# Gate-table store on another queue, later gathers, and a first expert step without output products

## The edit

The last gate table is stored from ScalarE's queue at the end of the pair stage, and SyncE stores only the four before it. GpSimd waits for `kept` before its first gather. TensorE's first step leaves out `outputs`, so the clearing of the buffers and its semaphore go, and so do VectorE's first five sums. The gathered rows ride on steps 1 to 60 instead of 0 to 59. ScalarE still loads the normed rows (`load_normed`) from its own queue after its first cast.

```diff
--- before.py
+++ after.py
@@ -1125,17 +1125,16 @@
         halved = [Count(sem(f"g_halved{i}"), 1) for i in range(DEEP)]
         summed = [Count(sem(f"g_summed{i}"), 1) for i in range(DEEP)]
         copied = [Count(sem(f"g_copied{i}"), 1) for i in range(DEEP)]
+        table = lambda b: g_dram[:, :, b * P:(b + 1) * P].rearrange("a c t -> c a t")
         block = ctx.enter_context(nc.Block())
 
         @block.sync
         def _(sp):
             sp.dma_start(iota[:, :], io["iota"]).then_inc(iota_in, 16)
-            for b in range(blocks):
+            for b in range(blocks - 1):
                 for i in range(DEEP):
                     copied[i].wait(sp, (b + 1) * PER_BLOCK // DEEP)
-                sp.dma_start(g_dram[:, :, b * P:(b + 1) * P].rearrange("a c t -> c a t"),
-                             whole[b % 2][:, :, :]).then_inc(
-                                 stored[b % 2] if b < blocks - 1 else kept, 16)
+                sp.dma_start(table(b), whole[b % 2][:, :, :]).then_inc(stored[b % 2], 16)
             for i in range(2):
                 sp.wait_ge(stored[i], 16 * ((blocks - i) // 2))
 
@@ -1239,6 +1238,9 @@
                 if q + AHEAD < DEEP:
                     seconds(step, m, q + AHEAD)
                 copy_out(blocks - 1, ROUNDS - 1, m, q)
+            for q in range(DEEP):
+                copied[q].wait(act, blocks * ROUNDS)
+            act.dma_start(table(blocks - 1), whole[last_whole][:, :, :]).then_inc(kept, 16)
 
 
 def expert_stage(nc, io, ident, x1_dram, xn_dram, g_dram, xt_hi, xt_lo, expert, gate, blocks, out, kept):
@@ -1308,7 +1310,7 @@
 
         row_in = [sem(f"x_row_in{i}") for i in range(RING)]
         names = ("rows_set gelu_g weighed ss_done eps_done ln_done rstd_done out_done fg_in "
-                 "xg_in xng_in xo_in u_ready cleared").split()
+                 "xg_in xng_in xo_in u_ready").split()
         e = {n: sem("x_" + n) for n in names}
         read = Count(sem("x_read"), RING)
         adds, stored = Count(sem("x_adds"), 2), Count(sem("x_stored"), 1)
@@ -1370,6 +1372,7 @@
                 nc.gpsimd.indirect_dma_start(
                     buf[:, :], None, table, bass.IndirectOffsetOnAxis(ap=index, axis=0)).then_inc(arrived, 16)
 
+            pool.wait_ge(kept, 16)
             with pool.Fori(0, BODIES) as body:
                 for half in range(2):
                     for row in range(4 * TOPK):
@@ -1409,12 +1412,11 @@
 
                 par = 1 - turn
                 if 0 in blocks_of:
-                    pe.wait_ge(e["cleared"], 8)
                     for j in range(2):
                         slo_done[j].wait(pe, v)
                         uplo_done[j].wait(pe, v)
                 for tb in blocks_of:
-                    adds.wait(pe, v * DENSE + (tb - 1))
+                    adds.wait(pe, v * DENSE + (tb - 1 - DENSE))
                     tok = slice(tb * P, (tb + 1) * P)
                     for half in range(2):
                         d = slice(half * 512, half * 512 + 512)
@@ -1429,15 +1431,22 @@
             for j in range(2):
                 t_done[j].give(pe)
             turn_down(0, 0, 0)
-            with pe.Fori(0, WINDOWS // 2) as pair:
+
+            def window(w, turn, first=False):
+                turn_down(w, 1, w + 1)
+                activations(w, 0)
+                if not first:
+                    outputs(w, 1 - turn, EARLY)
+                turn_down(w + 1, 0, w + 1)
+                activations(w, 1)
+                if not first:
+                    outputs(w, 1 - turn, LATE)
+
+            window(0, 0, first=True)
+            window(1, 1)
+            with pe.Fori(1, WINDOWS // 2) as pair:
                 for turn in range(2):
-                    w = pair * 2 + turn
-                    turn_down(w, 1, w + 1)
-                    activations(w, 0)
-                    outputs(w, 1 - turn, EARLY)
-                    turn_down(w + 1, 0, w + 1)
-                    activations(w, 1)
-                    outputs(w, 1 - turn, LATE)
+                    window(pair * 2 + turn, turn)
             outputs(WINDOWS, 1, EARLY + LATE)
 
         @block.scalar
@@ -1518,19 +1527,21 @@
             stored.give(act)
             split_down(0, 0)
             load_normed(0)
+            window(0, 0)
             for body in range(BODIES):
                 for i in range(2 * HALF):
+                    w = 1 + body * (2 * HALF) + i
                     b, first = body // (NH // 4), body % (NH // 4) == 0 and i == 0
                     g = body * 4 + i // HALF * 2 + i % HALF // 3
-                    window(body * (2 * HALF) + i, i % 2, {1: "early", 3: "late"}.get(i % HALF), g,
+                    window(w, w % 2, {1: "early", 3: "late"}.get(i % HALF), g,
                            b - 1 if first and b > 0 else None)
                     if g == (b + 1) * NH - 1 and i % HALF == 3 and b + 1 < blocks:
                         load_normed(b + 1)
-            for w in range(BODIES * 2 * HALF, WINDOWS):
-                window(w, w % 2, ended=blocks - 1 if w == BODIES * 2 * HALF else None)
+            for w in range(1 + BODIES * 2 * HALF, WINDOWS):
+                window(w, w % 2, ended=blocks - 1 if w == 1 + BODIES * 2 * HALF else None)
 
             for t in range(DENSE):
-                adds.wait(act, DENSE * WINDOWS + t + 1)
+                adds.wait(act, DENSE * (WINDOWS - 1) + t + 1)
                 last = A.activation(ring[t][:, :], xo[:, t, :], ACT.Square, accum_out=ssd[:, 0, t:t + 1])
             last.then_inc(e["ss_done"], 1)
             act.wait_ge(e["eps_done"], blocks + 1)
@@ -1588,9 +1599,11 @@
                                 ALU.subtract).then_inc(slo_done[j].sem, 1)
 
             def add_out(v, tb, par):
+                if v == 0:
+                    return
                 if tb == 0:
                     dve.wait_ge(e["xo_in"], 16)
-                dve.wait_ge(e["u_ready"], v * DENSE + (tb + 1))
+                dve.wait_ge(e["u_ready"], (v - 1) * DENSE + (tb + 1))
                 V.tensor_tensor(xo[:, tb, :], OB[(par + tb) % 2][:, :], xo[:, tb, :], ALU.add).then_inc(adds.sem, 1)
 
             def window(w, turn, rows=(), ended=None):
@@ -1606,11 +1619,6 @@
                 some(3)
                 low_part(w, turn, 0)
                 some(2)
-                if w == 0:
-                    dve.wait_ge(kept, 16)
-                    for j in range(2):
-                        for t in (s_hi[1][j], s_lo[1][j], up_hi[1][j], up_lo[1][j]):
-                            V.memset(t[:, :].bitcast(F32), 0.0).then_inc(e["cleared"], 1)
                 by_gate(w, 0)
                 if ended is not None:
                     mean(ended + 1)
@@ -1670,16 +1678,18 @@
             set_rows(0, 0)
             set_rows(1, 1)
             split_down(0, 0)
+            window(0, 0)
             for body in range(BODIES):
                 for i in range(2 * HALF):
+                    w = 1 + body * (2 * HALF) + i
                     b, opens = body // (NH // 4), body % (NH // 4) == 0 and i == 0
                     g = body * 4 + i // HALF * 2
                     first, end = FIRST[i % HALF], FIRST[i % HALF + 1]
-                    window(body * (2 * HALF) + i, i % 2, [
+                    window(w, w % 2, [
                         lambda n=n: gathered_row(b, g + n // (2 * TOPK), n // (2 * TOPK), n % (2 * TOPK))
                         for n in range(first, end)], b - 1 if opens and b > 0 else None)
-            for w in range(BODIES * 2 * HALF, WINDOWS):
-                window(w, w % 2, ended=blocks - 1 if w == BODIES * 2 * HALF else None)
+            for w in range(1 + BODIES * 2 * HALF, WINDOWS):
+                window(w, w % 2, ended=blocks - 1 if w == 1 + BODIES * 2 * HALF else None)
             for tb in range(DENSE):
                 add_out(WINDOWS, tb, 0)
             dve.wait_ge(e["ss_done"], blocks + 1)
```

## What the kernel has to compute

```python
# expert (T, 128) indices and gates (T, 128) come from the product-key router
def block(args):                      # 128 tokens at a time
    xi, ei, gi = args
    u = jnp.take(down, ei, axis=0)    # down, up: (16384, 1024)
    act = jax.nn.gelu(jnp.einsum('td,ted->te', xi, u), approximate=False)
    vv = jnp.take(up, ei, axis=0)
    return jnp.einsum('te,ted->td', gi * act, vv)
...
x = x + peer(rms_norm(x, norm2_g), peer_wq, peer_keys, peer_down, peer_up)
return rms_norm(x, final_g)
```

## Baseline

| | us |
|---|---|
| time, median of 3 (3256.04 to 3257.64) | 3257.55 |
| the profiled execution: time | 3253.45 |
| its span | 3251.6 |
| TensorE (PE) busy in the span | 3023.9 (93%) |
| VectorE (DVE) busy | 2661.4 (82%) |
| GpSimd (POOL) busy | 993.8 (31%) |
| step 0, first chunk's activations on PE | 1320.49 to 1328.94 |
| step 0, second chunk's activations begin | 1346.67 |
| gate rows (`gw`), 320 KB: issue to landing, median of 128 | 6.2 |

### One profiled run, no edit

One profiled execution on the slowest core, in us unless ns is written; L12 is line 12 of the kernel. 1 busy time (PEld: TensorE's weight loads), 2 busy tenths in 40 slices (PEclk: granted clock), 3 DMA queues, 4 the chain that ended last, 5 costly groups with the idle time before them and its releaser, 6 DMA issues.

```text
span 3251.6 us, 49970 instructions
## 1 busy us (share of the span) xinstructions
PE 3023.9 (93%) x18363; PEld 2646.6 (81%) x18363; DVE 2661.4 (82%) x5006; ACT 902.4 (28%) x1364; POOL 993.8 (31%) x825
## 2 busy tenths in 40 slices
PE   7999999899992875699999999999999999999998
PEld 5776777678782775699999999999999999999997
DVE  3565556278989995699999999999999999999954
ACT  3222332213221774122222222222222222222222
POOL 0000000000000000355555555555555555555500
PEclk9999999899996887799999999999999999999999
DMA  6000014101100376898898989898988998899931
GB/s 225 20 19 26 19 52 174 52 27 52 40 26 2 103 206 215 301 324 318 309 336 309 331 321 339 315 331 311 331 312 322 336 327 316 327 321 319 321 110 66
DMA packets 282900, 692.04 MB, mean 213 GB/s; under 512 B 26664, under 2 KB 111916, under 8 KB 282800
## 3 DMA queue, kind: packets, MB, share of 16 engines
q0 software_dynamic: 112896, 411.09, 36.2%
q1 hardware_dynamic: 167888, 272.60, 23.6%
q10 hardware_dynamic: 2016, 7.34, 0.6%
HBM read 632.23 MB, written 58.72 MB: 212 GB/s over the span
## 4 chain that ended last, share of the span: by engine, by line
PE 55%; DVE 3%; DMA 1%; issue 1%; ACT 0%; DVEq 0%; PEldq 0%
PE pj L1404 26%; PE ob L1424 26%; PE tr L1394 3%; DVE xg L1567 1%; DMA raw<-in_peer_down 1%; DVE xo L1594 1%; DVE dt_lo L1572 0%; DMA xng<-xn_scratch 0%; DVE ring L1560 0%; DVE xo L1689 0%; DVE s_lo L1587 0%; DVE pr L1578 0%; DVE up_lo L1613 0%; DVE up_hi L1613 0%; DVE up_lo L1582 0%
## 5 line engine op out<-in xcount | busy, mean ns | idle before, releaser
L1370 POOL DMA_INDIRECT ring<-in_peer_down,rows x384 | 476.0, 1240 | 834.4 <-issue 418.1
L1370 POOL DMA_INDIRECT ring<-in_peer_up,rows x384 | 484.2, 1261 | 344.8 <-DVE xg L1567 159.0
L1424 PE MATMUL ob<-up_hi,s_hi 128*128 128x512 f32 x1300 | 509.0, 392 | 9.7 <-DVE up_lo L1613 8.6
L1567 DVE SCALAR_TENSOR_TENSOR xg<-ring,weight,xg 128x1024 f32<-128x1024 f32 x384 | 493.7, 1286 | 20.9 <-DVE xg L1567 0.9
L1424 PE MATMUL ob<-up_lo,s_hi 128*128 128x512 f32 x1300 | 507.3, 390 | 0.0
L1424 PE MATMUL ob<-up_hi,s_lo 128*128 128x512 f32 x1300 | 506.9, 390 | 0.0
L1404 PE MATMUL pj<-xt_hi,dt_hi 128*128 128x320 f32 x2048 | 477.4, 314 | 0.0
L1404 PE MATMUL pj<-xt_lo,dt_hi 128*128 128x320 f32 x2048 | 466.5, 309 | 0.0
L1404 PE MATMUL pj<-xt_hi,dt_lo 128*128 128x320 f32 x2048 | 466.5, 309 | 0.0
L1560 DVE SCALAR_TENSOR_TENSOR ring<-ring,xng 128x1024 f32<-128x1024 f32 x384 | 454.4, 1218 | 0.3 <-DMA xng<-xn_scratch 0.3
L1594 DVE TENSOR_TENSOR xo<-ob,xo 128x1024 f32<-128x1024 f32 x325 | 395.3, 1219 | 42.9 <-PE ob L1424 42.3
(11 more groups left out here) (273 smaller groups left out, 3937.9 us busy)
## 6 DMA issues: line engine op xcount, KB each, us to landing
raw<-in_peer_down SPq DMA_DIRECT2D x129, 512.0 KB, 9.5
upr<-in_peer_up SPq DMA_DIRECT2D x128, 512.0 KB, 7.7
gate_scratch<-whole SPq DMA_DIRECT2D x5, 8192.0 KB, 30.3
gw<-gate_scratch SPq DMA_DIRECT2D x128, 320.0 KB, 6.2
weights<-in_w_in SPq DMA_DIRECT2D x7, 2048.0 KB, 15.3
weights<-in_peer_wq SPq DMA_DIRECT2D x4, 2048.0 KB, 7.9
ring<-in_peer_down,rows POOLq DMA_INDIRECT x384, 7.2
ring<-in_peer_up,rows POOLq DMA_INDIRECT x384, 7.2
```

The costliest lines, as they stand in the source:

```text
L1370: nc.gpsimd.indirect_dma_start(buf[:, :], None, table, bass.IndirectOffsetOnAxis(ap=index, axis=0)).then_inc(arrived, 16)
L1424: last = mm(OB[(par + tb) % 2][:, d], a[turn][j][:, tok], u[turn][j][:, d], start=(n == 0), stop=(n == 5))
L1567: V.scalar_tensor_tensor(xg[:, :], slot, weight[:, k:k + 1], xg[:, :], ALU.mult, ALU.add).then_inc(read.sem, 1)
```

## A guess before measuring

Bound by one chain at the joint of two stages: store, then first weights in the same queue. Step two 42 us earlier, 3 us and some for late gathers given back, written as 3257.5 - 40 = 3218 us, range 3207 to 3232.

## On the chip

The edit saved 0.61% of the run time.

With the change the kernel takes 3238.32 us, against 3257.6 us before: 0.9939 of the time, interval 0.9927 to 0.9951, or 19.3 us less. The forecast was 3218 us with a range from 3207 to 3232, so half of the forecast gain is missing. The profiled execution took 3234.2 us, 19.2 us less than the profiled one of before.

The account below looks back on a forecast made before the run.

Parts of the forecast that it names:

- the weights pass beside the store: At the joint of two stages, the first expert weights no longer queue behind the 39.7 us store; table there near 1308.5.
- a share for 2 MB of weights: Time added to the store's 30.3 us for weights loaded beside it: 4.7 us.
- The price of the gathers: Eight early gathers (4 MB) beside the store before the change were taken to cost it 9.4 us.
- the wait for cleared buffers and the 60 products on zeros: In TensorE's first step: an 8.61 us wait, 24 products until 1345.88, and 36 later ones taking 8.3 us.
- TensorE does all of the first step while the store lands: TensorE finishes step one before the gate rows, near 1315.5, and about 4 us of following work are done.
- the second step then starts near 1320: Step two starts near 1320 instead of near 1362, 42 us earlier.
- the gate rows' part: Before step two, gate rows land some 6.2 us after issue, near 1315.5; about 4 us more prepare the transpose's operand.
- ScalarE, held 21 us behind its own store by its load of the normed rows, does not matter: TensorE does all of step one even if ScalarE's load of the normed rows is held behind the store.
- The 3 us given back for the low clock: Loss of 3 us allowed for a low clock at the restart.
- The way to the other side: VectorE starts gathered rows late, TensorE waits each step until the 42 us are gone: about 3262 us; slower 0.03.

## Afterwards

### Why the prediction was wrong, and where it held

**Main cause.** The change saved 19.3 us and not the 39.5 forecast, because TensorE then waited 33.8 us, from 1298.9 to 1332.7, for the down rows of the second step's first chunk (the 0.5 MB of weights that its transpose reads). SyncE had issued them only at 1312.76, after its wait for the last 8 MB gate table to land and behind 3 MB of residual rows and norm weights in its queue. With the second step's down rows for both chunks issued ahead of that wait, and the 3 MB on another queue, the kernel took 3221.9 us, within 4 us of the forecast. The change itself took 3238.3.

**That the weights pass beside the store: right.** The first transpose started 8.7 us after the store's issue instead of 41.1. The store took 35.2 us, and 35.0 had been forecast as 30.3 us plus a share for 2 MB of weights. The price of the gathers behind that share was right: with the gathers beside the store again, it took 9.2 us more, and 9.4 had been read. That the sum came within 0.2 us is partly luck, as 30.3 us is a median over stores from 25.6 to 39.7 us, and the four earlier stores of the changed kernel have a median of 28.0.

**That the wait for cleared buffers and the 60 products on zeros go: right**, 25.1 us of TensorE's time.

**That TensorE does all of the first step while the store lands: wrong, and this is the step that failed.** The forecast took the second step's down rows for granted and gave them no term. In program order the transpose for the second step's first chunk stands before the first step's second chunk, and its rows were still held by SyncE. Before, nobody waited for this transfer: it was issued at 1316.7 behind the same 3 MB, landed near 1333.0, and its transpose started at 1345.9, after the wait for cleared buffers and the 24 early products on zeros. The change removed the work that had been hiding it, and left the transfer where it was: it landed at 1332.7.

**That the second step then starts near 1320: wrong by 23 us, the gate rows' part right.** It started at 1343.1. The gate rows did arrive as forecast, for VectorE at 1314.63. Issuing only the first chunk's rows early brought 5.8 us (3232.5), as the wait moved to the second chunk's rows behind the same 3 MB. With the 3 MB moved away as well, either behind the second step's fetches or to ScalarE's queue, the time was 3228.9 and 3228.8. With both chunks' rows early and the 3 MB on ScalarE's queue it was 3221.9, and the second step started 47.8 us after the store's issue, 46.6 having been forecast.

**That ScalarE, held 21 us behind its own store by its load of the normed rows, does not matter: right for the time, not for the schedule.** Freed of it alone the kernel took 3238.2 us; freed of it with all rows early, 3221.9 as without. But with the rows early and ScalarE held, TensorE stood 12.9 us for the operand that follows ScalarE's late cast, and did the first step's second chunk only after the store had landed. Only with ScalarE freed did it do all of the first step beside the store. The second step then started 2.2 us sooner, set by the gate rows, and the next wait for down rows took this back.

**The 3 us given back for the low clock: the size came out by luck.** The stretches in which TensorE worked at the lower level after idling grew by 3.1 us. Of these only 0.6 us belong to the restart that was foreseen, behind the first rows; 2.5 us were lost behind the wait of 33.8 us, which was not. In the 10 us up to 1335.17, with TensorE idle for most of them, the granted clock was 0.50 of full speed (the lower level, 1.2 GHz), in the next 10 us 0.86, and after that 1.00. The sum itself also has a slip: 42 us less 3 leave at most 39, and it subtracts 40; this is 1 us of the 20 that are missing.

**The way to the other side, that VectorE starts its gathered rows late and TensorE waits for it step after step: it did not happen.** From the second step to VectorE's last small operation the kernel took 1876.1 us, before 1876.3. (No term was given for its 3262 us, 4.5 us above the kernel before.) Starting the gathers at once, beside the store, brought nothing: 3242.2 us, some 4 us more and near the spread of single runs, and the store then took 44.4 us instead of 35.2.

**What stays open.** How the delay of the down rows splits between the order in one queue and the shared rate of the engines is shown only for one load: 21.3 us behind the 3 MB in its queue, 14.5 us with the 3 MB in another queue at the same time, 9.0 us with them later. (Two loads beside the store took 6.8 us each.) That moving the 3 MB behind or aside gave the same total is two effects that happen to be equal: the second step started after 50.9 us and 1886.0 us followed, against 56.5 and 1877.8. With both rows early, 6.1 us more than before were spent behind the start of the second step: a wait of 3.8 us for the third step's down rows, then the lower clock. So that the time came within 4 us of the forecast is not a sum that came true term by term, and whether this wait can be removed too was not tried.

### What to carry to other kernels

When a wait or filler work is taken out of a pipeline's first step, list every operand that the next instructions of the bottleneck engine need, in its program order, and for each one when its transfer is issued and what stands ahead of it in that queue. A transfer that nobody waits for in the profile may only be hidden by the work that is being removed. Fetch operands whose buffers are free before a queue's wait for something unrelated, and keep large loads that are needed later behind the small ones needed now, or on another queue.

### What the runs showed of the hardware

A load of 0.5 MB took 6.8 us beside an 8 MB store in another queue, and 21.3 us behind 3 MB in its own, with 4 MB of gathers alongside. The large store in another queue hurt it much less than a smaller load ahead of it. With the 3 MB moved to another queue at the same moment, and the gathers still alongside, it took 14.5 us. The Trainium skill, page "DMA: Bandwidth & Descriptors", section "Queues, rings and completion order", says that an engine takes a queue's descriptors in ring order and takes turns between queues; both halves agree with these runs (21.3 us behind the 3 MB in one queue, 14.5 us with them in another).

ScalarE's small load behind its own store blocked the engine itself: the issue lasted 21.14 us in the changed kernel, as SyncE's issue behind the same store had lasted 34.5 us before. So here the hold moved with the store to the engine that issues it.

The span before the store's issue, the same work in all ten profiled executions, varied by 7.5 us, more than a third of the effect under study. Distances from a common event, here the store's issue, told more than absolute times.
